# Decoder layer on 8 cores: every weight tile between mixer and FFN split into two 64-column tiles

**Profiler page.** One profiled execution on the slowest core, in us unless ns is written; L12 is line 12 of the kernel. 1 busy time (PEld: TensorE's weight loads), 2 busy tenths in 40 slices (PEclk: granted clock), 3 DMA queues, 4 the chain that ended last, 5 costly groups with the idle time before them and its releaser, 6 DMA issues.

```text
span 324.6 us, 10177 instructions; the slowest of 8 cores (318.3 to 324.6 us)
## 1 busy us (share of the span) xinstructions
PE 303.4 (93%) x4592; PEld 251.8 (78%) x4592; DVE 143.6 (44%) x304; ACT 130.5 (40%) x242; POOL 12.8 (4%) x42
## 2 busy tenths in 40 slices
PE   8997699999999996989999897999999999999992
PEld 8676488888888886989999897999967477585661
DVE  3564328787797768652263235200624120202203
ACT  4622827577775767701143124102236121302220
POOL 0052000000000000000020000000300000000000
PEclk9999589999999999999999999899999889888897
DMA  7999999999999999999999999999999999999701
GB/s 215 300 337 325 354 336 318 311 337 327 338 343 330 326 342 341 338 337 331 335 332 347 341 329 336 337 338 334 331 325 342 337 333 345 331 339 332 263 2 32
DMA packets 16494, 101.70 MB, mean 313 GB/s; under 512 B 1858, under 2 KB 2242, under 8 KB 5827
## 3 DMA queue, kind: packets, MB, share of 16 engines
q1 hardware_dynamic: 16144, 99.87, 91.7%
q10 hardware_dynamic: 308, 1.19, 1.3%
HBM read 100.79 MB, written 0.26 MB: 311 GB/s over the span
## 4 chain that ended last, share of the span: by engine, by line
PE 78%; DVE 6%; DMA 6%; SPq 4%; ACT 3%; issue 2%; DVEq 0%; ACTq 0%
PE ps L581 30%; PE ps L587 10%; PE ps L875 7%; PE ps L839 7%; PE ps L601 7%; DMA ring<-in_single 6%; PE ps L602 6%; PE ps L603 6%; SPq L538 3%; PE ps L848 2%; DVE hst L1257 1%; SPq L543 1%; PE ps L858 1%; DVE binp L1256 1%; DVE mult L1254 1%
## 5 line engine op out<-in xcount | busy, mean ns | idle before, releaser
L581 PEld LDWEIGHTS ps<-xw,ring 128*64 128x64 f32 x1536 | 47.2, 138 | 6.6 <-issue 6.6
L581 PE MATMUL ps<-xw,ring 128*64 128x68 f32 x1536 | 49.3, 225 | 1.3 <-issue 1.3
L581 PE MATMUL ps<-act,ring 128*64 128x68 f32 x1344 | 47.6, 227 | 1.9 <-issue 1.0
L581 PEld LDWEIGHTS ps<-act,ring 128*64 128x64 f32 x1344 | 43.6, 139 | 6.0 <-issue 4.0
L601 PE MATMUL ps<-x_hi,lw_hi 128*128 128x512 f32 x64 | 27.0, 422 | 5.7 <-DVE lw_lo L1184 5.7
L602 PE MATMUL ps<-x_lo,lw_hi 128*128 128x512 f32 x64 | 26.0, 406 | 0.0
L603 PE MATMUL ps<-x_hi,lw_lo 128*128 128x512 f32 x64 | 25.9, 404 | 0.0
L587 PE MATMUL ps<-act,ring 128*128 128x68 f32 x192 | 24.0, 278 | 0.0
L587 PEld LDWEIGHTS ps<-act,ring 128*128 128x128 f32 x192 | 22.3, 191 | 0.9
L601 PEld LDWEIGHTS ps<-x_hi,lw_hi 128*128 128x128 f32 x64 | 12.5, 196 | 9.6 <-issue 5.7
L1216 DVE SCALAR_TENSOR_TENSOR u<-ps,par,u 128x511 f32<-128x511 f32 (+2 forms) x24 | 17.9, 747 | 1.6 <-ACT u L994 1.0
(11 more groups left out here) (227 smaller groups left out, 501.8 us busy)
## 6 DMA issues: line engine op xcount, KB each, us to landing
ring<-in_stream SPq DMA_DIRECT2D x61, 1024.0 KB, 9.4
more<-in_stream SPq DMA_DIRECT2D x11, 1024.0 KB, 9.3
over_mem<-in_stream SPq DMA_DIRECT2D x10, 1024.0 KB, 9.6
ring<-in_single SPq DMA_DIRECT2D x18, 512.0 KB, 18.3
ring<-in_xt SPq DMA_DIRECT2D x3, 512.0 KB, 7.0
ring<-in_gates SPq DMA_DIRECT2D x2, 512.0 KB, 17.4
mem_t<-in_memt ACTq DMA_DIRECT2D x1, 1024.0 KB, 13.2
ring<-in_xh SPq DMA_DIRECT2D x2, 256.0 KB, 9.0
```

The costliest lines, as they stand in the source:

```text
L581: ins = mm(o[c:c + COLS], w[:, c:c + COLS], rhs, start=first, stop=last)
```

**Old kernel.**

| what | value |
|---|---|
| time, median of 2 runs | 324.92 us (324.75 to 325.09) |
| time of the profiled execution | 326.46 us |
| its span, slowest core (core 0) | 324.6 us |
| spans of the 8 cores | 318.3 to 324.6 us |
| granted TensorE clock by core | 0.948 to 0.974 |
| TensorE busy (matmul) | 303.4 us, 93% |
| weight load busy | 251.8 us, 78% |
| DMA | 101.70 MB, mean 313 GB/s |

**Task.**

```python
proj = x @ w_in[l]
...
y_lru = (jax.nn.gelu(lru_gate) * h) @ w_lru_out[l]
y_sc = (sc_b * causal_dwconv(sc_c * sc_h, sc_conv_w[l])) @ w_sc_out[l]
merged = (jax.nn.sigmoid(g_lru + b_merge[l, 0]) * y_lru
          + jax.nn.sigmoid(g_sc + b_merge[l, 1]) * y_sc)
x = layer_norm(DN_ALPHA * x + merged @ w_mix_out[l], ln1_g[l], ln1_b[l])
q = (x @ w_q[l]).reshape(bsz, s, N_XHEADS, XHEAD_DIM)
k = (mem @ w_k[l]).reshape(bsz, n_mem, N_XHEADS, XHEAD_DIM)
v = (mem @ w_v[l]).reshape(bsz, n_mem, N_XHEADS, XHEAD_DIM)
scores = jnp.einsum('bshd,bmhd->bhsm', q, k).astype(jnp.float32) * (XHEAD_DIM ** -0.5)
probs = jax.nn.softmax(scores, axis=-1).astype(v.dtype)
att = jnp.einsum('bhsm,bmhd->bshd', probs, v).reshape(bsz, s, D_MODEL)
x = layer_norm(DN_ALPHA * x + att @ w_xo[l], ln2_g[l], ln2_b[l])
gate = causal_dwconv(x @ w_ffn_gate[l], ffn_conv_w[l]) + ffn_conv_b[l]
ffn = (jax.nn.gelu(gate) * (x @ w_ffn_up[l])) @ w_ffn_down[l]
x = layer_norm(DN_ALPHA * x + ffn, ln3_g[l], ln3_b[l])
```

**Change tried.**

`FULL` becomes the empty set. Before, it held 20 tiles: 19 of the 56 between mixer and FFN (57, 60, 62, 65 and so on, three of every eight, none of the four from 92 to 95), and tile 113, one of the two gate tiles of the FFN that are multiplied ahead of the last step of the norm. After, `product` takes `columns` for every tile. The FFN's other tiles and those of the mixer never were in the set.

```diff
 COLS = 64


-FULL = {N_SCO + (8 * i + 4) // 3 for i in range(22)} - set(range(N_QT + 4, N_V))
+FULL = frozenset()
```

**Predicted.** Weight loads were to bound the end: of 18.2 us saved, 5.3 us counts, 13 become DMA waits, taking the slowest core from 324.6 to about 319.3 us; with a few tenths for waits and slow clock, 320.2 us, between 317.3 and 326.0.

**After the run.** Change in run time: +3.9%.

The changed kernel takes 339.05 us (median of 11 runs, 335.23 to 343.27) against 325.61 us (10 runs, 324.75 to 327.09) for the kernel before: a ratio of 1.0389, with a 95% interval of 1.0335 to 1.0443. The profiled execution of the changed kernel took 337.25 us; its slowest core is core 3 with a span of 335.5 us. In some executions of any of these kernels some cores of one die run at a lower clock and the time is some per cent longer; that matters for experiment 2, where it was so in three of four executions (333.19 to 336.15 us), and where the die without such cores had spans of 318.3 to 323.2 us in them.

A forecast was written before the change was run, and what follows sets the result against it.

The forecast's parts named there:

- The change takes 18.2 us of work out of TensorE's chain, and adds none: Between mixer and FFN: 20 tiles at 1.02 us instead of 1.93 take 18.2 us out of the chain, adding none.
- a floor of 318.7 to 319.5 us: At the kernel's end: cores held back by TensorE move towards this span, where last matmuls wait for weight loads.
- the 319.3 us of span: Slowest core, whole kernel: its span falls from 324.6 to about 319.3 us, a gain of 5.3 us.
- The clock takes back up to 8 us: Between mixer and FFN: at clock 0.81 throughout, some 78 us of work grows by about a tenth, 8 us.
- The other side: Between mixer and FFN: clock at 0.50 for long parts, column tiles about 2 us, time 335 us; slower chance 0.10.

The follow-up runs named there:

- experiment 2: Changed kernel with the 20 tiles each on one column group per block, half their product left out, 9270 instructions; 324.34 us in one of four executions, median 333.99 us.

**Why the prediction was wrong.**

The forecast was 320.2 us, within 317.3 to 326.0, with 74% on a change of less than 2%. The measured time is 339.05 us against 325.61, and the main cause is a wait that the forecast left out: **TensorE ran out of instructions.** Its program is fetched by DMA in blocks of 256 instructions, and while the weights fill the DMA engines a block comes every 6.4 to 7 us. A tile split into columns has twice the instructions of a full one and takes half its time, so without full tiles 256 instructions last 4.0 us, and TensorE stands still at eleven blocks before the FFN, for 0.7 to 3.6 us each. On core 3 these pauses add up to 24.7 us before the FFN, against 0.8 us before the change. With the same instructions but most weight loads cut to an eighth of their bytes, eleven split tiles ran 11.2 us without a pause, at a DMA share of 0.20 and a clock of 1.00; the pauses came back where whole loads ran. With as few instructions as before and no full tile (half of the product of those tiles left out), the profiled execution took 324.34 us, with spans of 319.9 to 322.5 us.

Point by point:

- *The change takes 18.2 us of work out of TensorE's chain, and adds none.* The first half held: four split tiles in a row took 4.0 us, 1.0 each, against 1.93 for a full one. "Adds none" is the step that failed. The 640 more matmul and weight load instructions were in the diff to be counted, and the page showed how instructions come: 36 packets, 0.59 MB, on a queue of their own. Before the change 256 instructions lasted 6.8 us on average, just the time in which a block arrives; the margin was nil, and core 3 had one pause of 0.8 us already.
- *The end is set by the weights' stream, with a floor of 318.7 to 319.5 us for the slowest core.* The floor is there, 1 to 3 us higher: with half of the full tiles put back the spans were 318.3 to 322.3 us, and there, as in the kernel without full tiles and with few instructions, the chain that ended last was made of loads. Between the 319.3 us of span and the 320.2 us forecast lies a step that no row carries: the two profiled executions took 1.8 to 1.9 us more than their longest span (326.46 against 324.6 us, 337.25 against 335.5). The changed kernel never reached the floor. TensorE fell so far behind that the stream itself had to wait 10 us for a free buffer, where before it waited 1.0 us (both on core 3), and the last load was issued at 312.0 us, though it no longer decided.
- *The clock takes back up to 8 us, if split tiles run at 0.81 throughout.* The size was about right, the reason was not. Split tiles ran mostly at 1.00 (core 3 shows 0.81 for 7 us of work between 225 and 240 us). The clock fell to 0.50 after pauses: 127 and 128 records took 5.6 to 6.0 us after three of them, against 4.0. In all core 3 spent 24 us at 0.50 before the FFN, against 3.4 us before the change, and TensorE's busy time fell by 8.9 us where 19 tiles at 0.91 us should have saved 17.3; the 8 us between are what the clock took, as far as the trace tells. The Trainium skill, page "TensorE: Matmul & The Clock Gate", section "Part 1: The HAM clock gate", calls the slow clock the default state which activity lifts; the trace agrees, with 0.50 granted after 3.0 us without a matmul and 1.00 before it.
- *The other side: the clock falls to 0.50 for long for want of full tiles, 335 us.* The side and nearly the time came true, by another mechanism and so by luck: the clock fell for a few us at a time after pauses, while split tiles in a row kept 1.00. The chance of 10% for slower was too small.
- The sum on core 3, as measured up to the FFN: 24.7 - 0.8 = 23.9 us more of pauses, and 8.9 us less of busy time (103.3 to 94.4 us), make 15.0 us; the FFN starts 14.9 us later, and the span grew by 14.8 us.

**What to carry to other kernels.**

Count the instructions of the engine that sets the end, and divide: how long do 256 of them last at the new speed, and how long does a block need while the DMA engines are full? The distance between packets of the instruction queue doesn't tell this in a kernel without pauses, as they come as often as they are asked for; the time from the entry into a block to the next landing does. In the kernel before that was 5.0 us (median of 71), and 1.4 us more until TensorE goes on. If the instructions last less than that, the engine will pause at each block, whatever its work has become; the sign is idle time put down to "issue", always at the same record number modulo 256. Matmuls that do more per instruction are then worth having even where the array itself would be faster with small ones: ten of the twenty full tiles were enough to bring the kernel from 339 us back to 326.84 us.

**What the runs showed of the hardware that was not expected.**

- An instruction block's time depends on the load on the DMA engines, and hardly on how many weight loads are queued. With three 1 MB loads under way its packet started 4.3 us after TensorE had entered the block before it (median over all cores), with two 4.1 us, though the loads landed in 7.1 us instead of 9.5. With the weight loads cut to an eighth it was 0.5 us, and blocks came as close as 3.5 us on core 3. The packet itself takes 0.9 us; what the 4.3 us ahead of it are made of stays open.
- After such a packet has landed TensorE needs another 1.0 to 1.6 us until its next instruction (84 pauses of all cores, median 1.4).
- Waits on a semaphore that has long been reached are not free on TensorE: eight of them ahead of a full-array matmul, four instructions, made 0.24 us of matmul up to 0.44 us.
